# Differential attention: value products in plain float32 from stationary transposed probabilities

## What was changed

Values are used as loaded, in plain float32, in two buffers; their parts are no longer made. The turned probabilities are copied out once (four slots), the low parts are gone. For each tile, the turned block is the stationary side and 128 columns of values move, eight products per tile; the result has the queries on the partitions, so `take` and `back` are gone and `finish` reads it from PSUM tile by tile. The order on TensorE changes: one half of a tile's value products stands before each of the two score maps.

```diff
-    HEADS, DQ, DV, LAG = 4, 64, 128, 8
+    HEADS, DQ, DV, LAG, SLOTS = 4, 64, 128, 4, 4
...
-            if i:
-                sp.wait_ge(self.v_parted, 2 * i)
-            sp.dma_start(self.vs, tokens(self.v[:, i * self.DV:(i + 1) * self.DV])).then_inc(self.v_loaded, 16)
+            if i >= 2:
+                sp.wait_ge(self.attended, TT * (i - 1))
+            sp.dma_start(self.vs[:, i % 2], tokens(self.v[:, i * self.DV:(i + 1) * self.DV])).then_inc(self.v_loaded[i % 2], 16)
...
-        self.part_values(pool, 0)
...
-                if t == 6:
-                    self.part_values(pool, i + 1)
...
-    def attend(self, pe, g, h):
-        i = 2 * g // TT
-        high, low = self.vp[i % 2][:, 0], self.vp[i % 2][:, 1]
+    def attend(self, pe, m, h):
+        i, t = divmod(m, TT)
         if h == 0:
-            pe.wait_ge(self.v_parted, 2 * i + 2)
-            if g:
-                pe.wait_ge(self.taken, g)
-        pe.wait_ge(self.low_out, 4 * g + 3 + h)
+            if t == 0:
+                pe.wait_ge(self.v_loaded[i % 2], 16 * (i // 2) + 16)
+            if m >= 2:
+                pe.wait_ge(self.finished, m - 1)
+        pe.wait_ge(self.turned_out, 2 * m + h + 1)
         for b in range(4 * h, 4 * h + 4):
-            for n, (values, part) in enumerate(((high, 0), (high, 1), (low, 0))):
-                last = pe.matmul(self.core.psum[:, 6, 0:2 * P], values[:, b], self.pT[:, g % 2, part, b], start=(b, n) == (0, 0),
-                                 stop=(b, n) == (KT - 1, 2))
+            last = pe.matmul(self.core.psum[:, 6 + m % 2, 0:self.DV], self.pT[:, m % self.SLOTS, b], self.vs[:, i % 2, b], start=b == 0, stop=b == KT - 1)
         if h == 1:
             last.then_inc(self.attended, 1)
...
             if 0 <= m - 2 < M:
                 self.turn(pe, m - 2)
-            g, h = divmod(m - 4, 2)
-            if 0 <= g < M // 2:
-                self.attend(pe, g, h)
-            if m + 1 < M:
-                self.scores(pe, m + 1, 0)
-                self.scores(pe, m + 1, 1)
-            if h == 0 and 0 <= g - 1 < M // 2:
-                self.back(pe, g - 1)
+            for c in range(2):
+                if 0 <= m - 3 < M:
+                    self.attend(pe, m - 3, c)
+                if m + 1 < M:
+                    self.scores(pe, m + 1, c)
...
         for m in range(M + self.LAG):
-            if m % 2 == 0 and 0 <= m - 6 < M:
-                self.take(act, (m - 6) // 2)
             if 0 <= m - 2 < M:
-                self.high(act, m - 2)
+                self.take_turned(act, m - 2)
             if m < M:
                 self.exps(act, m, 0)
                 self.exps(act, m, 1)
-            if m % 2 and 0 <= m - 7 < M:
-                self.finish(act, (m - 7) // 2)
+            if 0 <= m - 4 < M:
+                self.finish(act, m - 4)
...
-            for h in range(2):
-                if 0 <= m - 2 < M:
-                    self.low(dve, m - 2, h)
```

More of the change, by code:

```diff
@@ L1090, in __init__ @@
         half = heads // 2
-        self.pT, self.p = shared
+        self.pT, self.p = shaped(shared[0], (2, 2, KT, 2 * P)), shared[1]
         self.qk = own.take(3 if self.packed else 4, 2, S, dtype=F32R)
@@ L1143, in shared_place @@
     def shared_place(region):
-        return region.take(2, 2, KT * 2 * P, dtype=F32R).rearrange("p a b (k t) -> p a b k t", t=2 * P), region.take(2, S)
+        plain = region.core.placed(region.name + "_turned", region.at, DiffAttention.SLOTS * S, F32)
+        return region.take(8 * S, dtype=F32R), region.take(2, S), plain
     def run(self, engine, order, aside=None):
@@ L1430 @@
 class DiffAttention:
-    HEADS, DQ, DV, LAG = 4, 64, 128, 8
-    BY_POOL = ()
+    HEADS, DQ, DV, LAG, SLOTS = 4, 64, 128, 4, 4
     def __init__(self, core, name, q, k, v, out, neg_lam, neg_shift, loads_after, first_free, rest_free, pe_after, act_after, own, sets, shared):
@@ L1443, in __init__ @@
         self.M = self.HEADS * TT
-        self.pT, self.p0 = shared
+        self.pT, self.p0 = shaped(shared[2], (self.SLOTS, KT, P)), shared[1]
         here = [own.take(3, S, dtype=F32R) for c in range(2)]
         self.qk = [[sets[0], here[1]], [here[0], sets[1]]]
-        self.vp = [sets[2], own.take(2, TT, P, dtype=F32R)]
         self.p1 = own.take(2, S)
-        self.qs, self.ks, self.vs = own.take(2, S), own.take(2, S), own.take(TT, self.DV)
-        self.os_, self.oT = own.take(2, TT, self.DV), own.take(2 * P)
+        self.qs, self.ks, self.vs = own.take(2, S), own.take(2, S), own.take(2, TT, self.DV)
+        self.os_ = own.take(2, TT, self.DV)
         self.nmax, self.bias, self.ratio = own.take(4), own.take(2), own.take(2)
@@ L1453, in __init__ @@
         s = core.sem
-        self.loaded, self.v_loaded = core.sems(f"{name}_loaded", 2), s(f"{name}_v_loaded")
-        self.parted, self.v_parted = core.sems(f"{name}_parted", 2), s(f"{name}_v_parted")
+        self.loaded, self.v_loaded = core.sems(f"{name}_loaded", 2), core.sems(f"{name}_v_loaded", 2)
+        self.parted = core.sems(f"{name}_parted", 2)
         self.scored, self.peaked, self.neg_ready, self.shifted, self.expd = (
             s(f"{name}_{x}") for x in ("scored", "peaked", "neg_ready", "shifted", "expd"))
-        self.inverted, self.ratio_ready, self.combined = s(f"{name}_inverted"), s(f"{name}_ratio_ready"), core.sems(f"{name}_combined", 2)
+        self.inverted, self.ratio_ready, self.combined = s(f"{name}_inverted"), s(f"{name}_ratio_ready"), s(f"{name}_combined")
         self.opened = s(f"{name}_opened")
-        self.turned, self.high_out, self.low_out = s(f"{name}_turned"), s(f"{name}_high_out"), s(f"{name}_low_out")
-        self.attended, self.taken, self.backed, self.finished = (
-            s(f"{name}_{x}") for x in ("attended", "taken", "backed", "finished"))
+        self.turned, self.turned_out = s(f"{name}_turned"), s(f"{name}_turned_out")
+        self.attended, self.finished = s(f"{name}_attended"), s(f"{name}_finished")
         self.stored, self.stored_before = core.pool_stored, list(core.pool_stored_count)
@@ L1468, in __init__ @@
         self.exps_done = [(self.expd, 2 * self.M)]
[L1469 to L1475, removed]
+        self.results_out = [(self.finished, self.M)]
+        self.even_set_free = [(self.scored, 6 * TT)]
     def sync(self, sp):
@@ L1523, in open_vector @@
         dve.tensor_tensor(low, self.ks[:, 1], high.bitcast(F32), ALU.subtract).then_inc(self.parted[1], 2)
-    def part_values(self, pool, i):
-        high, low = self.vp[i % 2][:, 0], self.vp[i % 2][:, 1]
[L1527 to L1532, removed]
     def store(self, pool, i):
-        pool.wait_ge(self.finished, TT // 2 * (i + 1))
+        pool.wait_ge(self.finished, TT * (i + 1))
         dst = tokens(self.out[:, i * self.DV:(i + 1) * self.DV])
@@ L1576, in turn @@
     def turn(self, pe, m):
-        self.wait_combined(pe, m)
+        pe.wait_ge(self.combined, m + 1)
         for h in range(2):
             if m:
-                pe.wait_ge(self.low_out, 2 * (m - 1) + h + 1)
+                pe.wait_ge(self.turned_out, 2 * (m - 1) + h + 1)
             for j in range(4):
@@ L1638, in exps @@
             if m >= 2:
-                self.wait_combined(act, m - 2)
+                act.wait_ge(self.combined, m - 1)
             at = 2 * (m % 2) + 1
@@ L1646, in turned_half, with take_turned, finish @@
         return self.core.psum[:, 4 + h, :].rearrange("p (b t) -> p b t", t=P)
-    def part_of(self, m, part, h):
-        return self.pT[:, m // 2 % 2, part, 4 * h:4 * h + 4, m % 2 * P:(m % 2 + 1) * P]
-    def high(self, act, m):
+    def take_turned(self, act, m):
         for h in range(2):
             act.wait_ge(self.turned, 2 * m + h + 1)
[L1654 to L1665, removed]
+            if h == 0 and m >= self.SLOTS:
+                act.wait_ge(self.attended, m - self.SLOTS + 1)
+            act.activation(self.pT[:, m % self.SLOTS, 4 * h:4 * h + 4], self.turned_half(h), ACT.Copy).then_inc(self.turned_out, 1)
+    def finish(self, act, m):
+        i, t = divmod(m, TT)
         if t == 0 and i >= 2:
             act.wait_ge(self.stage_free[i % 2], i // 2)
[L1668 to L1673, removed]
+        act.wait_ge(self.attended, m + 1)
+        act.wait_ge(self.inverted, m + 1)
+        act.activation(self.os_[:, i % 2, t], self.core.psum[:, 6 + m % 2, 0:self.DV], ACT.Copy, scale=self.inv[:, m % 8, 0:1]).then_inc(self.finished, 1)
     def scalar(self, act):
@@ L1701, in weigh @@
         if m >= 8:
-            dve.wait_ge(self.finished, m // 2 - 3)
+            dve.wait_ge(self.finished, m - 7)
         dve.reciprocal(self.inv[:, m % 8], self.total[:, m % 8]).then_inc(self.inverted, 1)
@@ L1705, in weigh, with combine @@
         if m >= 2:
-            self.wait_combined(dve, m - 2)
+            dve.wait_ge(self.combined, m - 1)
         dve.tensor_scalar(self.ratio[:, m % 2:m % 2 + 1], self.total[:, m % 8, 0:1], self.inv[:, m % 8, 1:2], self.neg_lam,
```

(15 more changed lines are left out.)

## The program it belongs to

```python
def diff_attend_blocks(q1, q2, k1, k2, v, lam, scale):
    def one(args):                       # 128 queries
        a, b = args
        s1 = jnp.einsum('bqhd,bkhd->bhqk', a, k1).astype(jnp.float32) * scale
        s2 = jnp.einsum('bqhd,bkhd->bhqk', b, k2).astype(jnp.float32) * scale
        p = jax.nn.softmax(s1, axis=-1) - lam * jax.nn.softmax(s2, axis=-1)
        return jnp.einsum('bhqk,bkhd->bqhd', p.astype(v.dtype), v)
    ...
```

## The kernel as it stood

| | before |
|---|---|
| median of 3 runs | 2982.47 us (2982.1 to 2986.9) |
| profiled execution: its time, its span | 2974.82 us, 2973.1 us |
| TensorE (PE) busy in the span | 2829.1 us (95%) |
| VectorE (DVE), ScalarE (ACT), GpSimd (POOL) busy | 1760.2, 1175.2, 1341.9 us |
| differential attention: scores, first and last start | 2444.7 to 2618.8 us |
| maxima L1696, 64 | 75.5 us busy |
| combining L1713, 32 | 47.5 us |
| low parts L1718, 64 | 41.0 us |
| exponentials L1643, 64 | 71.2 us |
| copies of turned blocks L1656, 64 | 34.8 us |
| value products L1596, 384 | 53.5 us |
| turns L1583, 256; turns back L1607, 32 | 33.5 us; 6.1 us |

### Profiler output for the unedited kernel

One profiled execution on the slowest core, in us unless ns is written; L12 is line 12 of the kernel. 1 busy time (PEld: TensorE's weight loads), 2 busy tenths in 40 slices (PEclk: granted clock), 3 DMA queues, 4 the chain that ended last, 5 costly groups with the idle time before them and its releaser, 6 DMA issues.

```text
span 2973.1 us, 42867 instructions
## 1 busy us (share of the span) xinstructions
PE 2829.1 (95%) x15248; PEld 2379.6 (80%) x15248; DVE 1760.2 (59%) x3125; ACT 1175.2 (40%) x2142; POOL 1341.9 (45%) x962
## 2 busy tenths in 40 slices
PE   7999998899999999999999999999999978889999
PEld 6688958777888878888888788987878776678877
DVE  3799937538666651313057478981224939978861
ACT  3311166334222221314023457771323536767750
POOL 2233124464777777663255234335342534333235
PEclk9999997899999999999999999999999989999999
DMA  3123143332222126443855442404426753131223
GB/s 137 67 95 135 66 117 76 114 128 78 85 86 77 52 77 214 128 142 124 150 199 176 137 112 62 123 22 163 145 101 228 220 149 78 50 79 36 85 85 128
DMA packets 224370, 336.30 MB, mean 113 GB/s; under 512 B 81910, under 2 KB 152438, under 8 KB 223686
## 3 DMA queue, kind: packets, MB, share of 16 engines
q1 hardware_dynamic: 200790, 289.88, 32.5%
q10 hardware_dynamic: 22192, 39.98, 3.7%
q0 software_dynamic: 1216, 4.20, 0.5%
HBM read 235.20 MB, written 98.81 MB: 112 GB/s over the span
## 4 chain that ended last, share of the span: by engine, by line
PE 84%; DVE 6%; issue 3%; ACT 3%; DMA 2%; POOL 1%; SPq 1%; DVEq 0%; POOLq 0%; ACTq 0%; PEldq 0%
PE psum L737 16%; PE psum L2936 14%; PE psum L2568 8%; PE psum L3287 8%; PE psum L444 7%; PE psum L1275 4%; PE psum L1306 4%; PE psum L1286 4%; PE psum L530 3%; PE psum L984 2%; PE psum L1573 2%; PE psum L962 1%; PE psum L973 1%; PE psum L2243 1%; PE psum L2033 1%
## 5 line engine op out<-in xcount | busy, mean ns | idle before, releaser
L737 PE MATMUL psum<-parts_even,parts_ffn 128*128 128x512 f32 (+1 forms) x1344 | 287.4, 375 | 0.0
L2936 PE MATMUL psum<-parts_ffn 128*128 128x512 f32 x1152 | 273.9, 392 | 3.2 <-issue 2.3
L737 PE MATMUL psum<-parts_odd 128*128 128x496 f32 (+1 forms) x1344 | 268.5, 360 | 7.1 <-POOL parts_odd L652 6.2
L737 PEld LDWEIGHTS psum<-parts_even,parts_ffn 128*128 128x128 f32 x1344 | 238.5, 188 | 44.5
L737 PEld LDWEIGHTS psum<-parts_odd 128*128 128x128 f32 x1344 | 226.3, 191 | 42.2 <-POOL parts_odd L652 6.5
L2936 PEld LDWEIGHTS psum<-parts_ffn 128*128 128x128 f32 x1152 | 217.1, 189 | 50.8 <-issue 2.5
L444 PE MATMUL psum<-parts_mixer 128*128 128x512 f32 x912 | 210.8, 392 | 0.3 <-DVE parts_mixer L287 0.3
L444 PEld LDWEIGHTS psum<-parts_mixer 128*128 128x128 f32 x912 | 171.0, 188 | 35.9 <-DVE parts_mixer L287 0.5
L2311 DVE TENSOR_SCALAR_CACHE_REDUCE choose_flags<-arena,choose_bits 128x384 uint8<-128x384 f32 (+2 forms) x198 | 174.3, 942 | 1.2
L3287 PE MATMUL psum<-parts_ffn 128*128 128x512 f32 x720 | 167.3, 389 | 2.9 <-DVE arena L3093 1.6
L2936 PE MATMUL psum<-up_t,parts_ffn 128*128 128x512 f32 x684 | 168.7, 394 | 0.0
(11 more groups left out here) (423 smaller groups left out, 6480.7 us busy)
## 6 DMA issues: line engine op xcount, KB each, us to landing
arena<-ffn_down_k SPq DMA_DIRECT2D x44, 512.0 KB, 3.7
arena<-x SPq DMA_DIRECT2D x8, 2048.0 KB, 10.2
x<-arena SPq DMA_DIRECT2D x24, 512.0 KB, 3.9
arena<-w_in_e SPq DMA_DIRECT2D x24, 512.0 KB, 4.8
e_tokens<-arena ACTq DMA_DIRECT2D x24, 512.0 KB, 3.2
arena<-w_in_o SPq DMA_DIRECT2D x24, 496.0 KB, 5.9
arena<-ffn_up_b SPq DMA_DIRECT2D x11, 1024.0 KB, 4.9
up_raw_two<-ffn_up_b SPq DMA_DIRECT2D x11, 1024.0 KB, 4.9
```

What stands on the lines that cost most here:

```text
L737: last = pe.matmul(self.bank(t, n), self.hT[:, a, k, t * P:(t + 1) * P], w, start=(k, a, b) == (0, 0, 0), stop=(k, a) == (KT - 1, 1))
L2936: last = pe.matmul(self.core.psum[:, bank, :], slot[:, a, k, :], operand[b][:, k, :], start=opens and (k, a, b) == (0, 0, 0), stop=(k, a) ...
```

## Timing with the edit

Run time stayed within half a per cent, up by 0.24%.

The changed kernel takes 2987.92 us (median of 20 runs, 2981.47 to 2999.38), the kernel before on the same chips 2981.97 us (20 runs). The ratio is 1.0024, with a 95% interval of 1.0015 to 1.0034: slower by 4.5 to 10.1 us.

The account below looks back on a forecast made before the run. The prediction took a ring between TensorE and ScalarE, not nearly full VectorE, to hold the tile. It put 24 to 27 us more over 32 tiles, less perhaps 4 us back, at 3004 us, range 2986 to 3014 us.

Parts of the forecast that it names:

- The mechanism: TensorE and ScalarE ring in the steady tile: value products issued between first and second scores lengthen it, 0.75 to 0.85 us.
- the loop's growth: Loop over 32 tiles: 0.75 to 0.85 us more per tile, 24 to 27 us in all.
- what comes back: Outside the loop's growth: perhaps 4 us back, from a shorter drain and no splitting of values on GpSimd.
- VectorE's relief shortens no link of the ring: Steady tile: taking two low-part subtractions off VectorE, busy 38.40 of 40 us, shortens no step between TensorE and ScalarE.
- a plain float32 product costs two records and saves TensorE nothing: A tile's eight value products on TensorE: 16 passes, about 1.9 us against 1.67 before, no saving.
- the half of the value products between the scores: Between first and second scores on TensorE: half the passes, 0.90 to 1.03 us, where only 0.06 us was free.
- the turn back: TensorE work in the ring that the change removes: about 0.1 us a tile, 6.1 us in 32 tiles.
- a mean busy time of 0.11 us a record on another line: Line 2044: 288 records for 144 plain float32 products, 0.11 us each at 97 columns, used to size the passes.
- a drain of fewer steps: End of the stage: one of two sources of the perhaps 4 us that come back.
- the splitting on GpSimd: Ahead of the next head's queries: no splitting of values, the other source of the perhaps 4 us back.

## Looking back

### Why the prediction was right about the side and wrong about the size

The prediction said 3004 us, some 22 us slower: 24 to 27 us more in the loop over the tiles, less about 4 us that come back. The measured kernel is some 7 us slower (ratio 1.0024, 1.0015 to 1.0034), and some 12 us where runs with the same mean granted clock of TensorE are compared; in the traces the stage grew by 10.2 us. The mechanism was right, and both terms of the sum were off in the same direction: the loop's growth was put too high by some 6 us and what comes back too low by 5 us.

**The main cause, shown.** The changed kernel puts half of a tile's value products on TensorE between the tile's two score maps. That spot lies in a ring that each tile runs through once: first exponential on ScalarE, first scores, second scores and turn on TensorE, copies by ScalarE, next exponential. From the first scores to the second it went from 1.10 to 1.84 us, and the tile from 5.43 us on average to 6.05. With all value products moved ahead of both scores, and nothing else touched, the tile fell to 5.32 us and the kernel to 2968.14 us, 0.9953 of the kernel before. With all of them between the scores the tile was 6.94 us and the kernel took 3016.63 us. And the old kernel with only its order changed in that way took 3018.13 us. It is the place, not the plain float32 arithmetic, that made the kernel slower. The rest of the change is a gain that the order hid: about 13 us by the medians, 8.9 us of the stage by the traces.

**Right for the steady tile: VectorE's relief shortens no link of the ring.** VectorE was busy 38.40 of 40 us, and the change took 41.0 us of low-part subtractions off it. In the kernel with all products ahead of both scores, a reduction of nearly the same length was put back on VectorE, close to the old place (busy 37.79 of 40 us): the steady tile stayed at 5.32 us, and the kernel took 2970.38 instead of 2968.14 us. A nearly full engine was merely keeping pace with the ring. But the relief isn't worth nothing outside of the steady tiles, as the part on what comes back shows.

**Right: a plain float32 product costs two records and saves TensorE nothing.** 256 products left 512 records. With all sixteen records of a tile between the scores, the next scores began 1.70 us behind their start (2591.87 to 2593.57), 0.106 us each. The twelve rounded products, put in the same place in the old kernel, took 1.42 us by the same measure, so the new products hold TensorE 0.28 us longer a tile. The prediction had 1.9 against 1.67 us, by busy time. The Trainium skill, "FP8 and Floating Point Precision", section "TensorE Precision Notes", says that true FP32 goes through the array in four passes. An estimate from these four passes, for 128 columns at the 2.4 GHz level (granted clock 1.00 around that tile), is 0.213 us a product. The trace agrees, with 1.70 / 8 = 0.2125 us; four products in the changed kernel took 0.81 us, 0.2025 each.

**Wrong: the size of the ring's growth.** The step "0.75 to 0.85 us more per tile, 24 to 27 us" measured 0.62 us, 19.2 us over 31 tiles. The term that was mis-sized is the half of the value products between the scores: put at 0.90 to 1.03 us, it took 0.81 us from its start to the second scores (2599.23 to 2600.04). Of these 0.07 us had been free before, and 0.11 us came back because the turn back left the ring; the prediction named both. Its two sources were a mean busy time of 0.11 us a record on another line and 0.129 us a turn. Busy time contains the tail of a group (these eight records show 1.05 us), and the turn is another operation. What counts is how much later the next group starts.

**Wrong: what comes back.** The step "Back come perhaps 4 us" measured 9.0 us: 5.7 us in the drain, from the last tile's first exponential to the next stage's first scores (14.6 to 8.9 us), and 3.3 us in tiles that had been longer than the ring. The prediction counted a drain of fewer steps and the splitting on GpSimd, and nothing for VectorE's relief. The runs give the relief a part: with the reduction put back, in the kernel with all products ahead of both scores, the drain took 11.7 us instead of 9.2 and the tiles 2.5 us more, 5.0 us in the stage. In the tiles it works like this. In the kernel before, two tiles of the later part took 6.19 and 5.91 us (5.43 on average), because the combining took 3.0 and 2.7 us in them instead of 1.28, and VectorE was too full to make that up. In the changed kernel VectorE waits 1.30 us for TensorE in each tile, and such a delay disappears there: the combining that took 3.28 us, at 2506.05, left its tile at 6.03 us. These two tiles account for 1.2 us, and all tiles behind the first four for 1.5 of the 3.3 us. The other 1.8 us lie in the first four tiles of the stage, and neither these nor the rest of the drain were taken apart by a run. How much of the slack is the relief and how much the longer ring was not tried in the changed kernel itself.

The sum over the stage is then 19.2 - 9.0 = 10.2 us, and the trace has 10.2 (191.1 to 201.3 us). The medians of the runs say 4.5 to 10.1 us; the difference goes with the granted clock of the runs, and its cause stays open.

### What to carry to other kernels

When two in-order engines pass a tile back and forth, walk the ring once by start times before moving anything: what is issued between two of its steps is added to every tile, what is issued under the other engine's time is free as long as it fits there (0.37 us were left over here). An engine at 96% busy can still be one that only keeps pace; the test is whether it appears in the chain that ended last and whether more load on it lengthens the steady tile. It has no slack, though: where one of its instructions is delayed, or where the loop drains, its load shows in the time. And size a group of matmuls by the distance to the start of the next group, not by the mean of their busy time.

### What the runs showed of the hardware that was not expected

The combining of two SBUF operands on VectorE, 1.28 us by itself, took 2.7 to 3.3 us in a few tiles of every kernel here. In the kernel before one began at 2501.26 and took 3.02 us, while a GpSimd subtraction ran from 2500.81 for 2.39 us; its end, 2504.28, lies 1.08 us behind the end of that subtraction, 2503.20. The timelines of the two engines in the kernel before:

```profile
2501.26 3.02 DVE L1713 SCALAR_TENSOR_TENSOR both<-diff,diff,both 128x1024 f32<-128x1024 f32 x1
```
```profile
2500.81 2.39 POOL L1506 TENSOR_TENSOR diff<-diff,diff 128x1024 fp32r<-128x1024 f32 x1
```

With VectorE's load put back, one that began at 2503.40 beside a subtraction ending at 2505.54 ended at 2506.62, again 1.08 us later. As the combining takes 1.28 us by itself, it hardly moved while the subtraction ran. The Trainium skill, "SBUF — State Buffer", section "SBUF: two separate sides", says that VectorE and GpSimd share a pair of ports under an exclusive lock, which a VectorE operation with two SBUF inputs also needs against a GpSimd operation that reads SBUF. The trace agrees, with these two ends. The maxima, which read PSUM alone, kept their 1.2 us beside GpSimd (2.34 us for two, from 2497.31, with a subtraction running until 2499.63).

A plain float32 product of 128 columns took 0.2125 us of TensorE's time, two records, while twelve rounded products of 256 columns took 1.42 us from their start to that of the next scores (2596.83 to 2598.25 in the reordered old kernel), 0.118 each: per column the plain product is 3.6 times as long.
